# A layer norm behind the first output projection, three token chunks on one core: the next chunk's first output block is moved ahead of a chunk's last one, with its rounded copy, the sums of squares and one weight split moved to match

## The chip, the cores and the metric

One core of a Trainium2 chip runs the whole kernel. The metric is the time of one execution on the device in microseconds (us); lower is better. Five engines run side by side, each with its own instruction stream: the tensor engine (PE in the rows; PEld are its weight loads), the vector engine (DVE), the scalar engine (ACT), GpSimd (POOL) and the sync engine, which only issues transfers (SP). They are held together by semaphores alone: an instruction waits until a counter has reached a number.

## The reference, cut to what matters

```python
h = x @ w_in + b_in                                   # conv branch (u), pool branch (p)
mix = jnp.concatenate([o_conv, o_pool], axis=-1) @ w_out
x = layer_norm(DN_ALPHA * x + mix, ln1_g, ln1_b)      # the change is here
x = layer_norm(DN_ALPHA * x + cross_attn(x, mem_k, mem_v, xq_w, xo_w), ln2_g, ln2_b)
f = jnp.square(jax.nn.relu(x @ w1 + b1)) @ w2 + b2
x = layer_norm(DN_ALPHA * x + f, ln3_g, ln3_b)

def layer_norm(x, g, b):
    mu = jnp.mean(xf, axis=-1, keepdims=True)
    var = jnp.mean(jnp.square(xf - mu), axis=-1, keepdims=True)
    return ((xf - mu) * lax.rsqrt(var + LN_EPS)) * g + b
```

There are 1024 prompt tokens and 32 sample tokens, 1056 in all, and the model is 1024 wide.

## The kernel before

**Layout.** Features lie on the 128 partitions, tokens run along the free axis. The 1024 features are 8 blocks j of 128; the 1056 tokens are 3 chunks c of 384, 384 and 288 columns. Each f32 product is made of three rounded products (high x high, low x high, high x low; lines 806 to 808), so every weight and every activation must be split first: a rounded copy (high) and the remainder (low). A weight slab is 128x1024 and holds two output blocks of the projection here ("E2", slabs 32 to 35) or one of the query projection behind it ("XQ", slabs 36 to 43).

**The stretch of the change.** `E2` is the half of `w_out` that multiplies the conv branch. For each chunk c the tensor engine makes the 8 output blocks j = 2*turn + m (`half_chunk`, 12 matmuls of the chunk's width). Block j of chunk c goes to bank 3m+c and is added to the residual x by `join` on the vector engine. The norm works with a pivot: the first block of a chunk, once joined, is copied rounded into `first_round` on the scalar engine (`first`, line 1545), and minus the sum of its features over 128 is added by one matmul (line 931) at the end of every later block, and by a matmul of its own (line 1033) for the first block; line 2077 adds the latter. So block j = 1 of a chunk can't be finished before `first_round` of that chunk is there.

**The statistics.** As blocks are joined, the vector engine adds them up (`add`, line 2087), the scalar engine squares them (`square`, line 1551) and GpSimd adds the squares (`squares_added`, line 666). `ln_stats(1, c)` (lines 1003 and 1016; for the last chunk also 1005 and 1018) turns both sums into mean and mean square on the tensor engine. Those of chunks 0 and 1 stand behind block j = 2 of the next chunk, those of chunk 2 behind the first slab of XQ. Then the vector engine subtracts the mean (`centre`, 1992), takes a reciprocal (`invert`, 2002) and multiplies (`scale`, 2009); the scalar engine applies gain and bias and makes the high copy (`affine`, 1596 and 1600); GpSimd makes the low one (`ln_low`, 673). XQ's first two slabs are walked by chunks: (c0, slab 36), statistics of chunk 2, (c0, slab 37), (c1, 36), (c1, 37), (c2, 36), (c2, 37), and each matmul with slab 36 waits for the low copy of its block.

**Who sets the order.** Each engine's order is the order of the code in its block; nothing is scheduled. On the vector engine the joins of one chunk are interleaved by hand with the norm of the chunk before (`blocks`, `centre`, `invert`, `scale` in `ln_1`). On GpSimd the same stretch holds, in order: the sums of squares of chunks 0 and 1, four low copies of chunk 0, two sums of chunk 2, the split of slab 36 (lines 471 and 473), two sums, the other four low copies of chunk 0, the split of slab 37, the last two sums of chunk 2, the low copies of chunks 1 and 2. `used` counts finished E2 slabs and `split_done` split ones.

Of the kernel before, what the change touches and what calls it, by code (L numbers as in the profile page):

```python
# [8 lines left out]
NB = D // P  # L9
# [6 lines left out]
PB = 4  # L16
# [12 lines left out]
CHUNKS = ((0, 384), (384, 768), (768, 1056))  # L29
# [16 lines left out]
MEM_SLABS = S_E1 - S_K  # L46
# [75 lines left out]
def decoder_step(nc, hidden, xT, memT, slabs, pool_w, params, consts, conv_state, pool_state, dec_kv,  # L122
# [94 lines left out]
    def sem(name):  # L217
        if name not in sems:
            sems[name] = ctx.enter_context(nc.semaphore(name))
        return sems[name]  # L220
# [235 lines left out]
    def _(pool):  # L456
# [227 lines left out]
        ln_low(1, 0, 4)  # L684
        split(37, 1, 18, MEM_SLABS, freed=S_E2 + 2)
        squares_added(2, 5, 7)
        ln_low(1, 1)
        ln_low(1, 2)
# [109 lines left out]
    def _(pe):  # L798
# [221 lines left out]

        for c, (a, z) in enumerate(CHUNKS):
            for turn in range(4):
                if c == 0:
                    pe.wait_ge(split_done, S_E2 + turn + 1)
                slots = (wh, wl) if turn < 2 else (out_high, out_low)
                for m in range(2):
                    if turn == 0 and m == 1:
                        pe.wait_ge(sem("minus_set"), 1)
                    half_chunk("E2", turn % 2, turn, 0, m, c, PB + 1 if c == turn == m == 0 else None, slots, turn + m > 0)
                    if turn == 0 and m == 1:  # L1030
                        b = 6 + c % 2
                        take(b, FREED["C1"][b] + c // 2)
                        pe.matmul(ps[b][:, 0:z - a], minus128[:], first_round[:, a:z], start=True, stop=True).then_inc(full[b], 1)
                    if c and turn == 1 and m == 0:
                        ln_stats(1, c - 1)

# [308 lines left out]
    def _(act):  # L1345
# [182 lines left out]
        def out_high_half(n):  # L1528

            slot, high = n % 2, wh if n < S_E2 + 2 else out_high  # L1530
            act.wait_ge(sem(f"raw_in{slot}"), 16 * (n // 2 + 1 - MEM_SLABS // 4))
            act.wait_ge(used, S_E2)
            act.copy(high[:, slot, :], raw[:, slot, :]).then_inc(sem("out_w_high"), 1)
# [4 lines left out]
        def ln_1():  # L1538
# [18 lines left out]
            out_high_half(S_E2 + 3)  # L1557
            square(0, 3, NB)
            for c in (1, 2):
                first(c)  # L1560
                square(c, 0, 3)
                mean_square(c - 1)
                std(c - 1)
                square(c, 3, 5 if c == 1 else NB)
                affine(c - 1, 0)
                if c == 1:
                    square(c, 5, 7)
                affine(c - 1, 1)
                if c == 1:
                    square(c, 7, NB)  # L1570
            mean_square(2)
            std(2)
# [283 lines left out]
    def _(dve):  # L1856
# [204 lines left out]
        def ln_1():  # L2061
# [3 lines left out]
            def join(j, c):  # L2065
# [7 lines left out]
                dve.wait_ge(free[b], FREED["E2"][b] + turn + 1)  # L2073
                if j == 0:
                    b = 6 + c % 2
                    dve.wait_ge(full[b], FILLED["C1"][b] + c // 2 + 1)
                    tt(xf[:, 0, a:z], xf[:, 0, a:z], ps[b][:, 0:z - a], ALU.add).then_inc(sem("row_joined"), 1)
                else:
                    dve.sem_inc(sem("row_joined"), 1)

            def add(j, c):
# [11 lines left out]
            def blocks(c, lo, hi):  # L2093
                for j in range(lo, hi):
                    join(j, c)
                    if 0 < j < ROWS[c]:
                        add(j, c)

            blocks(0, 0, NB)
            blocks(1, 0, 3)  # L2100
# [7 lines left out]
            centre(0, 1)  # L2108
            blocks(1, 6, 7)
            scale(0, 1)  # L2110
            blocks(1, 7, NB)
# [458 lines left out]
```

## Time and profile before

| | us |
|---|---|
| median of 3 runs | 1407.75 (1407.72 to 1407.93) |
| profiled execution | 1407.99 |
| its span | 1406.2 |
| tensor engine busy in the span | 1336.0 (95%) |
| vector engine busy | 884.3 (63%) |
| GpSimd busy | 788.6 (56%) |
| scalar engine busy | 429.9 (31%) |

The span is the part of the profiled execution between its first and last instruction; 1.8 us lie around it. The shares are means over stages with different limits: what one stage waits for is read from its own stretch of the trace, here 296 to 385 us. In the rows further down, a time in square brackets is idle time of the engine just before the instruction, with what ended it; ends of matmuls are modelled, so their starts are read.

### The profile page before, as it was taken

How to read it: one execution, taken by the hardware profiler on the slowest of the kernel's cores; microseconds unless marked ns; L12 is line 12 of the kernel's file. 1: busy time of each engine (PE TensorE's matmuls, PEld its weight loads, DVE VectorE, ACT ScalarE, POOL GpSimd, SP SyncE). 2: the span in 40 equal slices, each digit the busy share in tenths (PEclk: the TensorE clock that was granted, in tenths of full speed). 3: DMA queues.
4: the chain of work that ended last, by engine and by line, in shares of the span. 5: the costliest groups of instructions: out<-in, count | busy, mean ns of one | idle time of the engine just before them, and what ended most of it. 6: DMA issues, size and time to landing. Idle time of an engine off the chain costs nothing.

```text
span 1406.2 us, 21849 instructions
## 1 busy us (share of the span) xinstructions
PE 1336.0 (95%) x8744; PEld 1289.2 (92%) x8744; DVE 884.3 (63%) x1034; ACT 429.9 (31%) x818; POOL 788.6 (56%) x579
## 2 busy tenths in 40 slices
PE   6999989998899999989999999999999999978996
PEld 6999978798899978989999999999999999968995
DVE  5899994457512752486663256234389999966767
ACT  4222432235512531154111131112243344411233
POOL 3476987445832714639233355333268999875522
PEclk9999999989999999999999999999999999998998
DMA  8223442110111265201323422333333222362112
GB/s 252 68 49 70 120 136 76 30 45 9 30 53 31 97 243 204 80 8 46 106 91 114 130 91 91 91 106 137 122 138 122 108 79 74 123 261 85 52 46 79
DMA packets 59018, 136.91 MB, mean 97 GB/s; under 512 B 21568, under 2 KB 27968, under 8 KB 56512
## 3 DMA queue, kind: packets, MB, share of 16 engines
q1 hardware_dynamic: 49184, 132.99, 29.0%
q10 hardware_dynamic: 9760, 2.93, 0.8%
q8 instruction: 47, 0.77, 0.2%
q14 instruction: 27, 0.22, 0.1%
HBM read 107.02 MB, written 28.88 MB: 97 GB/s over the span
## 4 chain that ended last, share of the span: by engine, by line
PE 62%; DVE 22%; POOL 7%; issue 4%; DMA 3%; ACT 2%; SPq 0%; DVEq 0%; ACTq 0%; POOLq 0%
PE bank L806 19%; PE bank L807 19%; PE bank L808 19%; DVE bank L1875 11%; POOL w_low L755 3%; DVE ffn_sum L2365 1%; DVE form_low L2337 1%; DMA w_raw<-slabs_in 1%; POOL x_low L673 1%; DVE weight_sums L2353 1%; DVE product_sums L2365 1%; POOL form_low L748 1%; DVE x_low L1862 1%; DVE form_full L2331 1%; PE bank L969 1%
## 5 line engine op out<-in xcount | busy, mean ns | idle before, releaser
L806 PE MATMUL bank<-x_high,w_high 128*128 128x384 f32 (+1 forms) x1200 | 391.0, 326 | 13.7 <-POOL w_low L473 11.5
L807 PE MATMUL bank<-x_low,w_high 128*128 128x384 f32 (+1 forms) x1200 | 388.1, 323 | 0.0
L808 PE MATMUL bank<-x_high,w_low 128*128 128x384 f32 (+1 forms) x1200 | 387.5, 323 | 0.0
L806 PEld LDWEIGHTS bank<-x_high,w_high 128*128 128x128 f32 x1200 | 226.1, 188 | 14.7 <-POOL w_low L473 10.4
L471 POOL TENSOR_TENSOR w_high<-w_raw,ones 128x1024 fp32r<-128x1024 f32 x51 | 97.5, 1911 | 249.5 <-issue 130.5
L807 PEld LDWEIGHTS bank<-x_low,w_high 128*128 128x128 f32 x1200 | 226.2, 188 | 0.1
L808 PEld LDWEIGHTS bank<-x_high,w_low 128*128 128x128 f32 x1200 | 226.0, 188 | 0.0
L2392 DVE TENSOR_TENSOR relu<-relu 128x384 f32<-128x384 f32 (+1 forms) x96 | 95.9, 1003 | 194.4 <-ACT relu L1787 194.4
L806 PE MATMUL bank<-form_high,w_high 128*128 128x264 f32 x672 | 194.6, 290 | 15.6 <-DVE ffn_sum L2365 9.2
L807 PE MATMUL bank<-form_low,w_high 128*128 128x264 f32 x672 | 193.4, 288 | 0.0
L808 PE MATMUL bank<-form_high,w_low 128*128 128x264 f32 x672 | 192.3, 286 | 0.0
L1875 DVE SCALAR_TENSOR_TENSOR bank<-mix_full,params,bank 128x1024 f32<-128x1024 f32 x116 | 149.6, 1290 | 4.5 <-DVE mix L1902 0.5
L806 PEld LDWEIGHTS bank<-form_high,w_high 128*128 128x128 f32 x672 | 128.3, 191 | 17.6 <-issue 13.3
L1787 ACT ACTIVATE relu<-bank,params 128x384 f32<-128x384 f32 (+1 forms) x96 | 52.9, 555 | 278.4 <-PE bank L808 278.4
L473 POOL TENSOR_TENSOR w_low<-w_raw,w_high 128x1024 fp32r<-128x1024 f32 x51 | 126.7, 2484 | 4.0
L808 PEld LDWEIGHTS bank<-form_high,w_low 128*128 128x128 f32 x672 | 128.6, 191 | 0.0
L807 PEld LDWEIGHTS bank<-form_low,w_high 128*128 128x128 f32 x672 | 128.4, 191 | 0.0
L755 POOL TENSOR_TENSOR w_low<-w_raw,w_high 128x256 fp32r<-128x256 f32 x96 | 88.6, 939 | 34.4 <-ACT w_high L1779 34.3
L806 PE MATMUL bank<-mix,w_high 128*128 128x384 f32 (+1 forms) x272 | 94.2, 346 | 10.4 <-DMA mix<-hidden 4.1
L807 PE MATMUL bank<-mix,w_high 128*128 128x384 f32 (+1 forms) x272 | 92.9, 341 | 0.0
L808 PE MATMUL bank<-mix,w_low 128*128 128x384 f32 (+1 forms) x272 | 92.1, 339 | 0.0
L755 POOL TENSOR_TENSOR w_low<-weight_sums,w_high 128x256 fp32r<-128x256 f32 x72 | 74.0, 1040 | 26.2 <-ACT w_high L1779 26.2
(280 smaller groups left out, 2701.0 us busy)
## 6 DMA issues: line engine op xcount, KB each, us to landing
w_raw<-slabs_in SPq DMA_DIRECT2D x110, 512.0 KB, 3.8
dec_kv<-dec_kv_in SPq DMA_DIRECT2D x16, 1024.0 KB, 5.4
hidden<-relu SPq DMA_DIRECT2D x24, 528.0 KB, 5.3
form_full<-hidden SPq DMA_DIRECT2D x24, 528.0 KB, 6.4
mix<-hidden SPq DMA_DIRECT2D x16, 528.0 KB, 9.2
hidden<-relu_low SPq DMA_DIRECT2D x8, 528.0 KB, 3.9
hidden<-unit_high SPq DMA_DIRECT2D x8, 528.0 KB, 4.9
scratch<-slabs_in SPq DMA_DIRECT2D x8, 512.0 KB, 3.9
```

What stands on the lines that cost most here:

```text
L471: pool.tensor_tensor(high[:, slot, :], raw[:, p, :], one, ALU.mult).then_inc(high_done, 1)
L473: pool.tensor_tensor(low[:, slot, :], raw[:, p, :], high[:, slot, :].bitcast(f32), ALU.subtract).then_inc(split_done, 1)
L673: pool.tensor_tensor(xl[:, j, a:z], xf[:, j, a:z], xh[:, j, a:z].bitcast(f32), ALU.subtract)\
L748: pool.tensor_tensor(forms_low[G % 2][:, i], f, forms_high[G % 2][:, i].bitcast(f32), ALU.subtract)\
L755: pool.tensor_tensor(wl_forms[:, f % 8, :], weight_source(U, i), wh_forms[:, f % 8, :].bitcast(f32), ALU.subtract)\
L806: pe.matmul(out, w_high, x_high, start=first, stop=False)
L807: pe.matmul(out, w_high, x_low, start=False, stop=False)
L808: return pe.matmul(out, w_low, x_high, start=False, stop=last)
L1787: act.activation(relu[:, p, a:z], ps[b][:, 0:z - a], ACT.Relu, bias=col("b1", j)).then_inc(free[b], 1)
L1875: return stt(out, u, w, conv_sum, ALU.mult, ALU.add)
L2365: tt(out, out, y, ALU.add).then_inc(sem("st_added"), 1)
L2392: tt(relu[:, p, a:z], relu[:, p, a:z], relu[:, p, a:z], ALU.mult).then_inc(sem("square"), 1)
```

## The change

1. Tensor engine: block j = 0 of chunk 1 is made between blocks 6 and 7 of chunk 0, and block 0 of chunk 2 between blocks 6 and 7 of chunk 1. The number of matmuls is the same.
2. Vector engine: the join of that block moves with it, ahead of block 7's (for chunk 2 also ahead of the last `scale` of chunk 0); adding the pivot's share to block 0 stays where it was, now as `shift_first`.
3. Scalar engine: `first(1)` moves ahead of the eighth square of chunk 0, `first(2)` ahead of the second half of chunk 0's `affine`.
4. Slab 37's rounded copy moves from GpSimd (line 471) to the scalar engine, among the squares of chunk 2; GpSimd keeps the low half and does it after the last two sums of squares of chunk 2 instead of before them.

```diff
@@ -682,8 +682,10 @@
         split(36, 0, 18, MEM_SLABS, freed=S_E2 + 1)
         squares_added(2, 3, 5)
         ln_low(1, 0, 4)
-        split(37, 1, 18, MEM_SLABS, freed=S_E2 + 2)
         squares_added(2, 5, 7)
+        pool.wait_ge(sem("out_w_high"), 4)
+        pool.sem_inc(high_done, 1)
+        pool.tensor_tensor(wl[:, 1, :], raw[:, 1, :], wh[:, 1, :].bitcast(f32), ALU.subtract).then_inc(split_done, 1)
         ln_low(1, 1)
         ln_low(1, 2)
         splits(38, 44)
@@ -1018,21 +1020,29 @@
                 last = pe.matmul(ps[3 + c][:, 0:z - a], inv64, last_square, start=False, stop=True)
             last.then_inc(full[3 + c], 1)
 
-        for c, (a, z) in enumerate(CHUNKS):
+        def out_block(c, turn, m):
+
+            a, z = CHUNKS[c]
+            if c == m == 0:
+                pe.wait_ge(split_done, S_E2 + turn + 1)
+            if turn == 0 and m == 1:
+                pe.wait_ge(sem("minus_set"), 1)
+            half_chunk("E2", turn % 2, turn, 0, m, c, PB + 1 if c == turn == m == 0 else None,
+                       (wh, wl) if turn < 2 else (out_high, out_low), turn + m > 0)
+            if turn == 0 and m == 1:
+                b = 6 + c % 2
+                take(b, FREED["C1"][b] + c // 2)
+                pe.matmul(ps[b][:, 0:z - a], minus128[:], first_round[:, a:z], start=True, stop=True).then_inc(full[b], 1)
+            if c and turn == 1 and m == 0:
+                ln_stats(1, c - 1)
+
+        for c in range(3):
             for turn in range(4):
-                if c == 0:
-                    pe.wait_ge(split_done, S_E2 + turn + 1)
-                slots = (wh, wl) if turn < 2 else (out_high, out_low)
                 for m in range(2):
-                    if turn == 0 and m == 1:
-                        pe.wait_ge(sem("minus_set"), 1)
-                    half_chunk("E2", turn % 2, turn, 0, m, c, PB + 1 if c == turn == m == 0 else None, slots, turn + m > 0)
-                    if turn == 0 and m == 1:
-                        b = 6 + c % 2
-                        take(b, FREED["C1"][b] + c // 2)
-                        pe.matmul(ps[b][:, 0:z - a], minus128[:], first_round[:, a:z], start=True, stop=True).then_inc(full[b], 1)
-                    if c and turn == 1 and m == 0:
-                        ln_stats(1, c - 1)
+                    if turn + m or c == 0:
+                        out_block(c, turn, m)
+                    if c < 2 and turn == 3 and m == 0:
+                        out_block(c + 1, 0, 0)
 
         def x_normed(n):
             def ready(c, k):
@@ -1527,9 +1537,9 @@
 
         def out_high_half(n):
 
-            slot, high = n % 2, wh if n < S_E2 + 2 else out_high
+            slot, high = n % 2, out_high if S_E2 + 2 <= n < S_XQ else wh
             act.wait_ge(sem(f"raw_in{slot}"), 16 * (n // 2 + 1 - MEM_SLABS // 4))
-            act.wait_ge(used, S_E2)
+            act.wait_ge(used, S_E2 if n < S_XQ else S_E2 + 2)
             act.copy(high[:, slot, :], raw[:, slot, :]).then_inc(sem("out_w_high"), 1)
 
         out_high_half(S_E2 + 1)
@@ -1555,19 +1565,25 @@
             first(0)
             square(0, 0, 3)
             out_high_half(S_E2 + 3)
-            square(0, 3, NB)
+            square(0, 3, 7)
+            first(1)
+            square(0, 7, NB)
             for c in (1, 2):
-                first(c)
                 square(c, 0, 3)
                 mean_square(c - 1)
                 std(c - 1)
-                square(c, 3, 5 if c == 1 else NB)
-                affine(c - 1, 0)
+                square(c, 3, 5)
                 if c == 1:
+                    affine(0, 0)
                     square(c, 5, 7)
-                affine(c - 1, 1)
-                if c == 1:
+                    first(2)
+                    affine(0, 1)
                     square(c, 7, NB)
+                else:
+                    out_high_half(S_XQ + 1)
+                    square(c, 5, NB)
+                    affine(1, 0)
+                    affine(1, 1)
             mean_square(2)
             std(2)
             affine(2, 0)
@@ -2071,12 +2087,14 @@
                     dve.wait_ge(full[b], FILLED["E2"][b] + turn + 1)
                 tt(xf[:, j, a:z], xf[:, j, a:z], ps[b][:, 0:z - a], ALU.add).then_inc(free[b], 1)
                 dve.wait_ge(free[b], FREED["E2"][b] + turn + 1)
-                if j == 0:
-                    b = 6 + c % 2
-                    dve.wait_ge(full[b], FILLED["C1"][b] + c // 2 + 1)
-                    tt(xf[:, 0, a:z], xf[:, 0, a:z], ps[b][:, 0:z - a], ALU.add).then_inc(sem("row_joined"), 1)
-                else:
+                if j:
                     dve.sem_inc(sem("row_joined"), 1)
+
+            def shift_first(c):
+                a, z = CHUNKS[c]
+                b = 6 + c % 2
+                dve.wait_ge(full[b], FILLED["C1"][b] + c // 2 + 1)
+                tt(xf[:, 0, a:z], xf[:, 0, a:z], ps[b][:, 0:z - a], ALU.add).then_inc(sem("row_joined"), 1)
 
             def add(j, c):
                 a, z = CHUNKS[c]
@@ -2092,11 +2110,17 @@
 
             def blocks(c, lo, hi):
                 for j in range(lo, hi):
+                    if j == 0:
+                        shift_first(c)
+                        continue
                     join(j, c)
                     if 0 < j < ROWS[c]:
                         add(j, c)
 
-            blocks(0, 0, NB)
+            join(0, 0)
+            blocks(0, 0, 7)
+            join(0, 1)
+            blocks(0, 7, NB)
             blocks(1, 0, 3)
             variance(0)
             centre(0, 0)
@@ -2107,6 +2131,7 @@
             blocks(1, 5, 6)
             centre(0, 1)
             blocks(1, 6, 7)
+            join(0, 2)
             scale(0, 1)
             blocks(1, 7, NB)
             blocks(2, 0, 3)
```

The first place is the scalar engine, at chunk 0's gain and bias. Before, `affine(0, 1)`, the eighth square and the rounded copy:

```order
L1551 ACTIVATE squares<-x_full 128x384 x2
L1596 ACTIVATE x_full<-x_full,params 128x384 x2
L1600 CAST x_high<-x_full 128x384
L1596 ACTIVATE x_full<-x_full,params 128x384
L1600 CAST x_high<-x_full 128x384
L1596 ACTIVATE x_full<-x_full,params 128x384
L1600 CAST x_high<-x_full 128x384 x2
L1551 ACTIVATE squares<-x_full 128x384
L1545 CAST first_round<-x_full 128x288
```

The same place now:

```order
L1561 ACTIVATE squares<-x_full 128x384 x2
L1555 CAST first_round<-x_full 128x288
L1612 ACTIVATE x_full<-x_full,params 128x384 x2
L1616 CAST x_high<-x_full 128x384
L1612 ACTIVATE x_full<-x_full,params 128x384
L1616 CAST x_high<-x_full 128x384
L1612 ACTIVATE x_full<-x_full,params 128x384
L1616 CAST x_high<-x_full 128x384 x2
L1561 ACTIVATE squares<-x_full 128x384
```

The copy of chunk 2's first block has moved ahead of eight instructions; the eighth square of chunk 1 has not moved.

The second place is the vector engine, between the mean of chunk 0 being taken off its second half and the last join of chunk 1. Before:

```order
L1992 TENSOR_TENSOR x_full<-x_full,bank 128x4x384
L2072 TENSOR_TENSOR x_full<-x_full,bank 128x384
L2087 TENSOR_TENSOR bank<-bank,x_full 128x384
L2009 TENSOR_TENSOR x_full<-x_full,bank 128x2x384 x2
L2072 TENSOR_TENSOR x_full<-x_full,bank 128x384
L2087 TENSOR_TENSOR scratch<-bank,x_full 128x384
L2072 TENSOR_TENSOR x_full<-x_full,bank 128x288
```

Now:

```order
L2008 TENSOR_TENSOR x_full<-x_full,bank 128x4x384
L2088 TENSOR_TENSOR x_full<-x_full,bank 128x384
L2105 TENSOR_TENSOR bank<-bank,x_full 128x384
L2088 TENSOR_TENSOR x_full<-x_full,bank 128x288
L2025 TENSOR_TENSOR x_full<-x_full,bank 128x2x384 x2
L2088 TENSOR_TENSOR x_full<-x_full,bank 128x384
L2105 TENSOR_TENSOR scratch<-bank,x_full 128x384
```

The 288 wide join of chunk 2 has moved ahead of the two multiplications of `scale(0, 1)`.

The third place is GpSimd, from the second pair of chunk 2's squares on. Before:

```order
L666 TENSOR_TENSOR scratch<-scratch,squares 128x288 x2
L673 TENSOR_TENSOR x_low<-x_full,x_high 128x384 x4
L471 TENSOR_TENSOR w_high<-w_raw,ones 128x1024
L473 TENSOR_TENSOR w_low<-w_raw,w_high 128x1024
L666 TENSOR_TENSOR scratch<-scratch,squares 128x288 x2
L673 TENSOR_TENSOR x_low<-x_full,x_high 128x384 x8
```

Now:

```order
L666 TENSOR_TENSOR scratch<-scratch,squares 128x288 x2
L673 TENSOR_TENSOR x_low<-x_full,x_high 128x384 x4
L666 TENSOR_TENSOR scratch<-scratch,squares 128x288 x2
L688 TENSOR_TENSOR w_low<-w_raw,w_high 128x1024
L673 TENSOR_TENSOR x_low<-x_full,x_high 128x384 x8
```

The last pair of squares has moved ahead of slab 37's split, and the rounding of that slab (line 471) has left the engine.

## Rows read from the trace of the kernel before

**Rows 1.** Where the tensor engine waited, 285 to 400 us: engine, releaser, us, times, longest.

```profile
PE bank L931 <- ACT first_round L1545: 3.8, 1, 3.8
PE bank L1016 <- issue: 2.6, 1, 2.6
PE bank L806 <- POOL w_low L473: 1.5, 1, 1.5
```

**Rows 2.** Timeline, scalar engine: start, duration, line, operation, count, idle before and releaser.

```profile
333.63 1.31 ACT L1596 ACTIVATE x_full<-x_full,params 128x384 f32<-128x384 f32 x2 [0.99 <-DVE x_full L2009]
...
337.68 0.52 ACT L1551 ACTIVATE squares<-x_full 128x384 f32<-128x384 f32 x1
338.11 0.41 ACT L1545 CAST first_round<-x_full 128x288 fp32r<-128x288 f32 x1
...
364.74 0.40 ACT L1581 ACTIVATE scratch<-bank 128x288 f32<-128x288 f32 x1
```

**Rows 3.** Timeline, vector engine, 332 to 356 us.

```profile
332.65 1.81 DVE L2009 TENSOR_TENSOR x_full<-x_full,bank 128x768 f32<-128x768 f32 x2
...
346.41 0.45 DVE L2072 TENSOR_TENSOR x_full<-x_full,bank 128x288 f32<-128x288 f32 x1 [1.19 <-PE bank L931]
347.08 0.47 DVE L2087 TENSOR_TENSOR bank<-bank,x_full 128x288 f32<-128x288 f32 x1 [0.21 <-DVEq L2079]
...
355.65 1.82 DVE L2009 TENSOR_TENSOR x_full<-x_full,bank 128x768 f32<-128x768 f32 x2
```

**Rows 4.** Timeline, GpSimd engine, 339 to 378 us.

```profile
339.23 4.11 POOL L673 TENSOR_TENSOR x_low<-x_full,x_high 128x384 fp32r<-128x384 f32 x4
343.30 1.74 POOL L666 TENSOR_TENSOR scratch<-scratch,squares 128x288 f32<-128x288 f32 x2
344.99 1.90 POOL L471 TENSOR_TENSOR w_high<-w_raw,ones 128x1024 fp32r<-128x1024 f32 x1
...
349.32 1.77 POOL L666 TENSOR_TENSOR scratch<-scratch,squares 128x288 f32<-128x288 f32 x2
351.06 3.93 POOL L673 TENSOR_TENSOR x_low<-x_full,x_high 128x384 fp32r<-128x384 f32 x4
354.96 1.89 POOL L471 TENSOR_TENSOR w_high<-w_raw,ones 128x1024 fp32r<-128x1024 f32 x1
356.92 2.38 POOL L473 TENSOR_TENSOR w_low<-w_raw,w_high 128x1024 fp32r<-128x1024 f32 x1
359.26 1.74 POOL L666 TENSOR_TENSOR scratch<-scratch,squares 128x288 f32<-128x288 f32 x2
360.95 7.80 POOL L673 TENSOR_TENSOR x_low<-x_full,x_high 128x384 fp32r<-128x384 f32 x8
371.20 6.71 POOL L673 TENSOR_TENSOR x_low<-x_full,x_high 128x288 fp32r<-128x288 f32 x8 [2.45 <-ACT x_high L1600]
```

**Rows 5.** Timeline, tensor engine, single matmuls.

```profile
328.25 0.34 PE L931 MATMUL bank<-first_round,minus 128*128 128x384 f32 x1
...
367.97 0.34 PE L806 MATMUL bank<-x_high,w_high 128*128 128x384 f32 x1
...
376.40 0.29 PE L806 MATMUL bank<-x_high,w_high 128*128 128x288 f32 x1
...
379.59 0.30 PE L806 MATMUL bank<-x_high,w_high 128*128 128x288 f32 x1
```

**Rows 6.** Chain of work that ended last, in order: start, us, what.

```profile
342.54 1.28 PE bank L1003 x2
...
361.10 1.30 PE bank L1016 x2
362.40 0.96 PE bank L1018 x2
```

**Rows 7.** Busy time by stretch: us, per engine busy (x), granted clock, DMA share, GB/s.

```profile
338.50:344.40 5.90, 5.83 (x20) 4.96 (x20) 2.77 (x5) 1.82 (x5) 5.76 (x7) 0.53 0.00 0
361.10:364.60 3.50, 3.50 (x9) 2.93 (x10) 0.00 (x0) 3.50 (x8) 3.50 (x4) 0.52 0.30 117
```

## The prediction

> **What bounds the kernel now.** The tensor engine, so a change can only give back time in which it waits or runs at its low clock. I read the waits of the tensor engine first, in the stretch that the change touches, then the chain of work that ended last through it, then the timelines of the engines that release it, then the granted clock. The reader is to see this in each.
>
> The waits name three places [rows 1]. The first, 3.8 us, is before the pivot matmul of block 1 of chunk 2: the rounded copy `first_round` is not there. The scalar engine's timeline tells why [rows 2]: it starts `affine(0, 1)` at 333.63, goes on to the eighth square at 337.68, and only then copies, at 338.11. The second, 2.6 us, is before line 1016 of chunk 2's statistics; its releaser reads "issue", but the instruction waits for the last of chunk 2's sums of squares, and GpSimd finishes those at 360.95, where its next work starts [rows 4]. The chain resumes at 361.10 [rows 6]. The third, 1.5 us, is for the split of slab 38, which starts when the tensor engine is through with (c2, slab 36).
>
> The clock adds to the first two. Behind them the granted clock is 0.53 for 5.9 us and 0.52 for 3.5 us [rows 7], that is 1.2 instead of 2.4 GHz: nearly the whole of both stretches. The engine had been idle before both. So the first wait costs 3.8 us and up to 2.9, the second 2.6 and about 1.7. Some 11 us in this stretch are not work. What the change gives back of them is decided by who is late next.
>
> **Part by part.** Widths first. 48 matmuls of 384 columns lie between 367.97 and 376.40 [rows 5]: 0.176 each, 2.3 for a block of 12 with its pivot matmul, 4.2 for a slab and chunk of 24. 24 of 288 columns lie between 376.40 and 379.59: 0.133 each, 1.6 for 12 of them, 3.2 for 24. At the low clock 12 of 288 with the pivot take 3.1 (13 x 288 / 1.2 GHz).
>
> *Chunk 0 to chunk 1.* No wait of the tensor engine is here now, and the block that is pulled forward does not alter when the statistics of chunk 0 are reached. Block 7 of chunk 0 comes 12 x 0.176 = 2.1 us later; its join, square and sum follow in some 2.5 us (0.6, 0.5 and 1.0, scaled from [rows 2 to 4], and the releases between), and the statistics stand 4.4 us behind it on the tensor engine (two blocks, 2.1 + 2.3). Cost: nothing, the cover is the 1.9 us that are left.
>
> *The copy for chunk 2.* The new join on the vector engine stands right ahead of `scale(0, 1)`, which starts at 332.65 [rows 3]. It starts there, lasts 0.45 and holds back what follows for 0.67, as a join of this width does between 346.41 and 347.08. The copy can start at 333.2 and is there at 333.6. The tensor engine gets to the pivot matmul at 328.25 + 0.2 + 1.6 + 2.3 + 1.6 = 333.9 [rows 5]. The 3.8 us go. The margin is 0.3, but nothing hangs on it, as the next step shows.
>
> *What is late next.* `scale(0, 1)` is 0.67 later, so `affine(0, 1)` starts at 334.3 and the eighth square at 338.35, and GpSimd starts its first low copies at 339.23 + 0.67 = 339.9 instead of 339.23 [rows 4]. Line 1016 of chunk 1's statistics waits for the sum in front of these. The tensor engine is there at about 337.3 (block 2 is done at 336.0; line 1003 waits for the vector engine's last sum, which comes 0.67 + 1.8 + 1.4 after 332.65, at 336.5, and takes 0.65), and now waits there until 340.05, the 0.15 being the release as from 360.95 to 361.10. So the first wait is not removed but moved behind three blocks of work. It is some 2.7 us, with 0.6 in front of line 1003. I expect the clock to fall there too, since little work stands between 336.0 and 340.05, as before the first row of [rows 7].
>
> *GpSimd as the bound.* From 339.9 on it has no gap, and its order alone gives these ends [rows 4]. Four low copies 4.07: 343.97. Two sums 1.69: 345.66. Slab 36: 344.99 to 349.32 is 4.33: 349.99. Two sums 1.74: 351.73. Four low copies 3.90: 355.63. Two sums 1.69: 357.32. Low half of slab 37, 356.92 to 359.26, 2.34: 359.66. Eight low copies 7.80: 367.46. So the sums that line 1016 of chunk 2 needs are there at 357.3 instead of 360.95, and slab 37 is ready at 359.7 instead of 359.26.
>
> *The tensor engine over it.* In (c0, slab 36) it is paced by the low copies and ends 0.6 after the last: 356.2. The statistics, four groups of 0.48 (half of the 0.96 at the low clock in [rows 6]): 357.2, a wait of 0.2, 358.4. It waits 1.4 for slab 37 and starts it at 359.8. Before, it started it at 363.36, where line 1018 ended, at the low clock. Then 4.2 + 4.2 + 4.2 bring it to 372.4 (the low copies of chunk 1, ready at 367.46, just fit: its last product starts at 367.7), and (c2, slab 36) would end at 375.6.
>
> *The last chunk's norm.* Those matmuls need the low copies of chunk 2, which start at 371.20 with the scalar engine as the releaser [rows 4]. Its chain begins with the join of block 3 at 346.41, goes without a gap on the vector engine to `scale(1, 0)` at 355.65 [rows 3], then through both halves of `affine(1, ...)` to the mean square at 364.74 [rows 2]. Only the first link waits for the tensor engine. With the clock low from 340.05, line 1016 takes 1.28 as line 1003 does in [rows 6], block 3 its 3.1, and the join starts at 344.6, 1.8 earlier; the low copies end at 371.20 + 6.71 - 1.8 = 376.1 and (c2, slab 36) at 376.6. Where the clock falls some tenths into line 1016, or rises before block 3 ends, the join is up to 2.3 earlier and the end is 376.1. Before it is 379.59. The gain is 3.0 to 3.5 us; I take 3.3, the middle.
>
> *The rounded copy on the scalar engine.* A cast of 128x1024 is not in the rows. The copy of 288 columns takes 0.41 and that of 384 of a square 0.52, which gives about 1.1 for 1024; between 0.5 (no gain from length) and 1.9 (GpSimd's time for it, line 471). It stands behind the fifth square, after which the scalar engine waits for the vector engine's reciprocal, and what is queued behind it, three squares and `affine(1, 0)`, is not due before that. At either bound it costs nothing. It waits for two finished E2 slabs, the second of them being block 3 of chunk 2, which stands ahead of that square anyhow.
>
> *Everything after.* The split of slab 38 starts when (c2, slab 36) ends, so the 1.5 us wait stays as it is, 3.3 earlier, and the stages behind are released by the tensor engine. Sum: 1407.99 of the profiled execution less 3.3 is 1404.7. The median shown is 0.24 below the profiled execution, so the forecast is 1404.5.
>
> **A rule on the clock.** The rows show two low stretches, 5.9 and 3.5 us, behind two idle times [rows 7]. The Trainium skill, TensorE: Matmul & The Clock Gate, Part 1: The HAM clock gate, says that the gate looks at the engine in time slots of its own that do not follow the kernel, and that the same kernel shows 6, 11 or 14 slow matmuls depending on how they fall. The trace agrees as far as its two stretches differ in length. By the rows alone the moved wait is followed by a low clock and the sum is 3.0 to 3.5; by the rule it may also be followed by none, which is the second rival, or the shorter waits at 357 to 360 may catch one, which is the first.
>
> **The rivals.**
> - *The clock falls once more before slab 37.* From 352 to 359.8 the tensor engine works and waits by turns (0.45 of every 0.98 us, then 0.2, then 1.4). For it: a third of that stretch is idle. Against it: no low clock follows the 1.5 us wait, alone of the three. Low for 3.5 us it loses 1.75, and (c2, slab 36) ends at 377.4: gain 2.2, 1405.6. Low for 5.9 it loses 3.0: gain 1.0, 1406.8.
> - *The clock stays high at 340.* Then block 3 ends by 342.4, chunk 2's norm is early, and the tensor engine itself sets the end, 375.6: gain 4.0, 1403.8. For it: the idle time is broken by line 1003. Against it: 2.6 us were enough the other time.
> - *The gain is lost behind the stretch*, to a transfer or a wait that comes at its own time: up to 3.3, so 1404.5 to 1407.8. For it speaks that the kernel has later waits for transfers; against it that those are issued on counters that the tensor engine drives.
> - *Slower.* Place: slab 36 and 37 of chunks 0 and 1, 353 to 376. If the tensor engine's work by turns holds it at the low clock there, the statistics take 3.8 instead of 1.9 (360.1), and each slab and chunk of 24 takes 7.7 instead of 4.2: 367.8, 375.5. Back at full speed it would end at 382.9, 3.3 later than now: 1411.1. The point from which it decides is a low clock until 368; a stretch of 15 us has no like in the rows. The stretches seen give the first rival instead.
> - *The change doesn't do what it says*, if `first_round` still comes late. The statistics wait until 340.05 in any case with 1.7 us of work in front, so a copy at 337 would cost nothing.
>
> **How the numbers follow.** The forecast has 0.48, the clock staying high 0.18, the second low stretch 0.22, the loss behind 0.08, slower 0.04. The last rival has no price of its own. Range 1403.3 to 1406.4: it takes in the forecast, the high clock at 4.0 with half a us beside it, and the first rival but for its longer stretch. 0.2%, 2.8 us, is about what a measurement of this kernel can tell from no change; the gain of 3.3 is just above it. Faster by more: the forecast and the high clock nearly whole, little of the rest, 0.66. Within: 0.30. Slower: 0.04.
>
> **What would show it.** The wait before the pivot matmul of block 1 of chunk 2 is gone, and one of about 2.7 us stands before line 1018, the old 1016, of chunk 1's statistics. Chunk 2's statistics wait under 0.5. The first product with slab 37 starts near 359.8, released by line 688. GpSimd has no gap from 339.9 to 367. (c2, slab 36) ends near 376. The prediction is wrong if GpSimd's sequence has gaps, if a low clock follows 357, or if the wait for slab 38 grows over 1.5.

## The result, and the profile after

| | before | changed |
|---|---|---|
| median, first comparison | 1408.13 us (1407.72 to 1409.59, 6 executions) | 1402.51 (1402.13 to 1404.06, 6) |
| ratio to before, with its 95% interval | | 0.996 (0.9947 to 0.9973) |
| profiled execution, and its span | 1407.99, 1406.2 | 1404.06, 1402.3 |

The changed kernel is faster by 5.6 us by the ratio, 3.8 to 7.5 by its interval. Forecast were 3.3 us, to 1404.5, in a range that ended at 1403.3; 1402.51 lies below it. The two profiled executions differ by only 3.9.

The waits of the tensor engine after, 285 to 400 us (engine, line, releaser: us in total, times, longest), against [rows 1]:

```profile
PE bank L1018 <- ACT squares L1561: 2.4, 1, 2.4
PE bank L808 <- POOL w_low L473: 1.5, 1, 1.5
PE bank L808 <- POOL w_low L688: 1.1, 1, 1.1
PE bank L808 <- POOL x_low L673: 0.5, 3, 0.2
PE bank L1005 <- DVE scratch L2105: 0.5, 1, 0.5
```

The 3.8 us for the rounded copy are gone and so are the 2.6 before chunk 2's statistics. In their place stand 2.4 before line 1018 of chunk 1's statistics, 1.1 for slab 37 and 0.5 twice. The wait for slab 38 is what it was.

The scalar engine after, timeline, against [rows 2]:

```profile
333.32 0.43 ACT L1555 CAST first_round<-x_full 128x288 fp32r<-128x288 f32 x1 [0.49 <-DVE x_full L2088]
334.31 1.31 ACT L1612 ACTIVATE x_full<-x_full,params 128x384 f32<-128x384 f32 x2 [0.56 <-DVE x_full L2025]
...
338.36 0.52 ACT L1561 ACTIVATE squares<-x_full 128x384 f32<-128x384 f32 x1
...
347.86 1.03 ACT L1543 CAST w_high<-w_raw 128x1024 fp32r<-128x1024 f32 x1
```

The rounded copy comes 4.8 us earlier, the eighth square 0.68 later, and the cast of a weight slab takes 1.03.

GpSimd after, timeline, against [rows 4]:

```profile
339.91 3.88 POOL L673 TENSOR_TENSOR x_low<-x_full,x_high 128x384 fp32r<-128x384 f32 x4
...
345.47 1.90 POOL L471 TENSOR_TENSOR w_high<-w_raw,ones 128x1024 fp32r<-128x1024 f32 x1
...
355.42 1.77 POOL L666 TENSOR_TENSOR scratch<-scratch,squares 128x288 f32<-128x288 f32 x2
357.14 2.37 POOL L688 TENSOR_TENSOR w_low<-w_raw,w_high 128x1024 fp32r<-128x1024 f32 x1
359.46 7.84 POOL L673 TENSOR_TENSOR x_low<-x_full,x_high 128x384 fp32r<-128x384 f32 x8
369.06 6.69 POOL L673 TENSOR_TENSOR x_low<-x_full,x_high 128x288 fp32r<-128x288 f32 x8 [1.76 <-ACT x_high L1616]
```

It runs without a gap from 339.91 to 367.3. The last low copies start at 369.06 instead of 371.20.

The tensor engine after, single matmuls of the timeline, against [rows 5]:

```profile
334.12 0.30 PE L933 MATMUL bank<-first_round,minus 128*128 128x288 f32 x1
...
340.05 1.62 PE L1018 MATMUL bank<-scratch,consts 128*128 128x384 f32 x2 [2.45 <-ACT squares L1561]
...
359.56 0.44 PE L808 MATMUL bank<-x_high,w_high 128*128 128x384 f32 x1 [1.07 <-POOL w_low L688]
...
376.31 0.29 PE L808 MATMUL bank<-x_high,w_high 128*128 128x288 f32 x1
...
381.13 0.43 PE L808 MATMUL bank<-x_high,w_high 128*128 128x384 f32 x1 [1.46 <-POOL w_low L473]
```

And the last one in the trace of before, the first product with slab 38:

```profile
384.41 0.43 PE L806 MATMUL bank<-x_high,w_high 128*128 128x384 f32 x1 [1.46 <-POOL w_low L473]
```

The first product of (c2, slab 37) comes at 376.31 instead of 379.59, and slab 38 at 381.13 instead of 384.41: 3.3 earlier. The first pivot matmul, ahead of all of this, was 0.2 later in this execution (296.93 against 296.75), so the stretch itself gave 3.5.

Granted clock by stretch, after (us, busy per engine, granted clock third from the end), against [rows 7]:

```profile
340.00:343.40 3.40, 3.35 (x11) 2.77 (x12) 0.57 (x1) 0.80 (x2) 3.40 (x4) 0.50 0.00 0
359.60:363.00 3.40, 3.40 (x19) 3.40 (x20) 0.00 (x0) 3.40 (x8) 3.40 (x4) 1.00 0.49 154
```

One low stretch of 3.4 us is left of the 5.9 and 3.5 before, and slab 37 starts at 2.4 GHz.

**Where the rest of the difference is.** The table gives three times in us, read at the same places in every trace, from the starts of matmuls. a is from the first pivot matmul to the first product with slab 38, the stretch of the change. b is from the first decode score to the first product with a kept slab (`w_keep`), code that the change doesn't touch. c is from slab 38 to the last matmuls of the kernel, and holds b. The last column is the ratio to before from timed executions.

| trace | a | b | c | ratio (95%) |
|---|---|---|---|---|
| before, three traces | 87.7, 87.6, 87.6 | 54.7, 54.5, 54.7 | 1009.4, 1009.8, 1009.4 | 0.9998 (0.9986 to 1.0009), 1.0004 (0.9993 to 1.0015) |
| changed, three traces | 84.2, 83.9, 84.3 | 52.9, 53.0, 53.0 | 1008.7, 1007.8, 1006.7 | 0.996 (0.9947 to 0.9973), 0.9972 (0.9962 to 0.9983), 0.9975 (0.9966 to 0.9985) |
| order_only | 89.1 | 53.0 | 1007.6 | 1.0008 (0.9998 to 1.0018) |
| split_only | 86.6 | 52.9 | 1007.6 | 0.9986 (0.9978 to 0.9995) |
| both_highs | 84.2 | 53.0 | 1005.6 | 0.9969 (0.9958 to 0.998) |
| early_eighth, early_again | 80.8, 80.8 | 53.0, 53.1 | 1006.9, 1006.2 | 0.9957 (0.9942 to 0.9971), 0.9938 (0.9919 to 0.9958) |
| before_late1 | 90.2 | 53.1 | 1009.7 | 1.0016 (1.0006 to 1.0025) |
| after_late2 | 86.1 | 52.9 | 1009.6 | 1.0004 (0.9995 to 1.0014) |
| after_late3 | 88.0 | 54.6 | 1011.9 | 1.0007 (0.9997 to 1.0018) |

a repeats within 0.4 us in the three traces of each of the two kernels. It gives the change 3.5 us (means 87.6 and 84.1). Behind it the three traces of the changed kernel take 1.8 us less than the three of before (means 1009.5 and 1007.7). Most of that is b; c alone differs by 2.0 us among the three traces of the changed kernel.

### The profile page after: what moved, and what is told of

The parts are those of the page before. It is cut to its first block, busy times and chain, and to the rows that moved or that the text cites. A ratio compares the mean times of both kernels' runs of the same rounds, so it can differ in the third digit from the quotient of the medians.

```text
span 1402.3 us, 21849 instructions
## 1 busy us (share of the span) xinstructions
PE 1334.8 (95%) x8744; PEld 1287.5 (92%) x8744; DVE 884.3 (63%) x1034; ACT 431.3 (31%) x819; POOL 784.7 (56%) x578
## 4 chain that ended last, share of the span: by engine, by line
PE 59%; DVE 23%; POOL 7%; issue 4%; DMA 3%; ACT 3%; SPq 0%; DVEq 0%; ACTq 0%; POOLq 0%
PE bank L808 19%; PE bank L809 18%; PE bank L810 18%; DVE bank L1891 11%; POOL w_low L757 3%; POOL x_low L673 1%; DVE ffn_sum L2390 1%; DVE weight_sums L2378 1%; DMA w_raw<-slabs_in 1%; ACT x_full L1612 1%; DVE form_low L2362 1%; DVE form_full L2356 1%; DVE product_sums L2390 1%; POOL form_low L750 1%; DVE bank L2018 1%
```

## The experiments

**The kernel before and the changed kernel again.** No edit; two more comparisons and two more traces each.

> The kernel before once more, unchanged, for a second trace of it. Theory A (the gain is made in the stretch of the first norm and handed on one for one): the trace agrees with the first one after 400 us within 0.5 us everywhere. Theory B (what stands behind the stretch takes more or less time depending on where its waits and low clock stretches fall): the two traces of the same code differ from each other by 0.5 us or more somewhere behind 400 us. Ratio 1.000.

> The changed kernel once more, unchanged. Theory A: 3.5 us faster than before in every stage from 380 us on and at the end, ratio 0.9975. Theory B: 3.5 us faster up to 500 us and 4 to 6 us at the end, ratio 0.9957 to 0.997, with the difference made behind 500 us at a different clock or a different wait.

> The changed kernel a third time, for its gain over many more executions: the first two comparisons gave 5.6 and 3.9 us, with intervals of 1.8 and 1.5. Theory A (3.5 us from the stretch and nothing else; single executions of one program differ by several us for reasons ahead of and behind it): the new comparison lies at 3.5, the three together within 3.5 +- 1. Theory B (1 to 2 us more behind the stretch, because of the change): 5 us, and the decode scores are followed by full clock in this trace again.

> The kernel before a third time, for a third trace. From the first product with slab 38 to the end it took 1009.4 and 1009.8 us in two traces, 1007.6 to 1008.7 in four traces of changed kernels; 1.7 of that lies in the decode scores, where a low clock followed a 1.4 to 1.7 us wait for keys in both traces of before and in none of the other four. Theory A (chance of the execution): this one may show 52.9 us between the first decode score and the first product with a kept slab. Theory B (caused by the program or by its timing): 54.5 again. Ratio 1.000.

Measured: the ratios and traces above. Single executions spread far more than the first three showed. Before ran between 1403.25 and 1410.46 us in 33 executions of the first of these comparisons, the changed kernel between 1399.96 and 1404.77 in nine. The first two traces of before are 1.7 us apart, but not where theory B said: the first pivot matmul comes at 296.75 in one and at 295.06 in the other, ahead of everything discussed here, and at 295.1 to 295.3 or 296.5 to 296.9 in all the others. Counted from there, the places of the table agree within 0.5 us to the end. Times of two traces are therefore compared below from the first pivot matmul on. The later two comparisons of the changed kernel give 3.9 and 3.5 us. All three, weighted by their intervals, give 4.1, with 0.9 to either side: the 3.5 of the stretch lie inside.

What theory B said of the clock behind 500 us held in the traces. This is the wait for decode keys in before and after, and the granted clock behind it. Before, timeline and stretches:

```profile
511.49 1.93 PE L1103 MATMUL bank<-dec_kv,dec_q 128*32 128x256 f32 x16 [1.68 <-DMA dec_kv<-dec_kv_in]
...
511.50:514.50 3.00, 3.00 (x21) 1.73 (x22) 0.00 (x0) 0.00 (x0) 0.00 (x0) 0.50 0.59 221
```

After:

```profile
507.83 1.07 PE L1113 MATMUL bank<-dec_kv,dec_q 128*32 128x256 f32 x16 [1.32 <-DMA dec_kv<-dec_kv_in]
...
507.90:511.30 3.40, 3.40 (x36) 2.82 (x37) 0.11 (x1) 0.59 (x1) 0.00 (x0) 1.00 0.90 306
```

The same scores ran at 1.2 GHz in one and at 2.4 in the other, 21 matmuls in 3.0 us against 36 in 3.4. The low clock was there in three of three traces of before, and in none of the three of the changed kernel. The length of the wait doesn't decide it: it was 1.38 us in the second trace of before, with the low clock, and 1.41 in two of the changed kernel, without.

Three traces each are few, and the timed executions say how often this happens, since the mean granted clock of each is on record: 0.9791 of full speed in 111 of before, 0.9819 in 27 of the changed kernel. Low being half of full, that is 58.6 and 50.7 us at the low clock, 7.9 less with 1.3 to either side. In the stretch each of the three traces of the changed kernel has 6.8 less (3.4 in place of 10.2). That leaves 1.1, with the same 1.3, for all that stands behind, where the traces show 3.4 less at the decode scores alone. So the average pair of executions differs there by less than the three pairs of traces.

**The two halves of the change apart.** `order_only` undoes item 4:

```diff
-        squares_added(2, 5, 7)
-        pool.wait_ge(sem("out_w_high"), 4)
-        pool.sem_inc(high_done, 1)
-        pool.tensor_tensor(wl[:, 1, :], raw[:, 1, :], wh[:, 1, :].bitcast(f32), ALU.subtract).then_inc(split_done, 1)
+        split(37, 1, 18, MEM_SLABS, freed=S_E2 + 2)
+        squares_added(2, 5, 7)
...
-                    out_high_half(S_XQ + 1)
```

> The new order of blocks, joins and rounded copies alone; slab 37 is split on GpSimd ahead of the last two sums of squares, as before. If GpSimd is the bound of the stretch: its sequence ends the sums of chunk 2 at 361.6 (0.7 later than before), line 1016's wait grows to about 4 us and the first product with slab 37 comes near 364; time within 1 us of before, from 0.7 us slower to 0.5 faster, although the 3.8 us wait for the first rounded copy is gone. If the tensor engine's own waits were the bound: 2 us or more faster.

`split_only` makes the same edit in the other direction in the kernel before, with the cast behind the fifth square of chunk 2.

> The split of slab 37 alone: rounded copy on the scalar engine, low half on GpSimd behind the last two sums of squares; blocks in the order of before. If GpSimd is the bound: no wait before line 1016 of chunk 2, the first product with slab 37 near 359.4, then held by the low copies of chunk 2, whose chain has not moved (end of (c2, slab 36) near 378.4 instead of 379.6): 1.2 us faster. If the two halves of the change add up, order_only and this one together give the 3.3 of the stretch; I expect them not to, 0.5 against 3.3.

Measured for `order_only`: the ratio is 1.0008, from 0.3 us faster to 2.5 slower, which can't be told from no change; in its one trace the stretch is 1.5 us longer. Its waits on the tensor engine, 285 to 400 us:

```profile
PE bank L1016 <- issue: 4.3, 1, 4.3
PE bank L1016 <- ACT squares L1559: 2.5, 1, 2.5
```

and GpSimd's timeline in it:

```profile
353.70 1.90 POOL L471 TENSOR_TENSOR w_high<-w_raw,ones 128x1024 fp32r<-128x1024 f32 x1
355.68 2.37 POOL L473 TENSOR_TENSOR w_low<-w_raw,w_high 128x1024 fp32r<-128x1024 f32 x1
358.00 1.74 POOL L666 TENSOR_TENSOR scratch<-scratch,squares 128x288 f32<-128x288 f32 x2
359.68 7.77 POOL L673 TENSOR_TENSOR x_low<-x_full,x_high 128x384 fp32r<-128x384 f32 x8
```

The wait of 3.8 us for the rounded copy is gone here too, and it is worth nothing: GpSimd finishes the last sums at 359.68, which from the first pivot matmul on is 0.2 us later than in before (64.4 and 64.2), and the tensor engine, sooner at line 1016, waits 4.3 us there instead of 2.6. So in this order the stretch is bound by GpSimd's sequence. The other 1.3 us of the longer stretch is the clock: it was low from 359.1 to 365.9, twice as long as in before. The runs with added work, further down, show that the order of before can have it too.

`split_only` gave 2.0 us (0.7 to 3.1) by the ratio and 1.0 in the stretch, with 1.2 expected; it still has the 3.8 us wait for the copy. By the traces the halves give -1.5 (-0.2 without the longer low clock) and +1.0 apart and +3.5 together: the order makes the tensor engine early, the split makes GpSimd early enough to use it.

**Is GpSimd still the bound in the changed kernel?** `both_highs` casts slab 36 on the scalar engine too:

```diff
-        split(36, 0, 18, MEM_SLABS, freed=S_E2 + 1)
+        pool.wait_ge(sem("out_w_high"), 4)
+        pool.sem_inc(high_done, 1)
+        pool.tensor_tensor(wl[:, 0, :], raw[:, 0, :], wh[:, 0, :].bitcast(f32), ALU.subtract).then_inc(split_done, 1)
...
                 std(c - 1)
+                if c == 2:
+                    out_high_half(S_XQ)
```

> The changed kernel with slab 36's rounded copy on the scalar engine too (behind the root of chunk 1's variance), which takes 1.9 us out of GpSimd's gapless sequence. If GpSimd sets the end of the stretch: the first product with slab 37 comes 1.9 earlier and so does slab 38, 1.9 faster than the changed kernel. If the norm of chunk 2 on the vector and scalar engines sets it, as the prediction's sum has it: slab 37 starts 1.9 earlier, but the low copies of chunk 2 still begin at the same time and (c2, slab 36) ends within 0.3 of where it does; no gain over the changed kernel.

Measured: the stretch is 84.2, as in the changed kernel, and the ratios overlap (0.9969 with 0.9958 to 0.998 against 0.9972 and 0.9975). GpSimd in it, timeline:

```profile
357.16 7.87 POOL L673 TENSOR_TENSOR x_low<-x_full,x_high 128x384 fp32r<-128x384 f32 x8
368.78 6.68 POOL L673 TENSOR_TENSOR x_low<-x_full,x_high 128x288 fp32r<-128x288 f32 x8 [3.74 <-ACT x_high L1620]
```

Slab 37 was ready 2.0 us earlier (60.5 instead of 62.5 from the first pivot matmul), and the time was spent waiting 3.74 instead of 1.76 us for the scalar engine. The end of the stretch is set by the norm of chunk 2 on the vector and scalar engines, as the prediction's sum had it.

**Removing the wait that came in its place.** `early_eighth` changes the changed kernel at four places:

```diff
             join(0, 2)
-            scale(0, 1)
             blocks(1, 7, NB)
+            scale(0, 1)
...
                     first(2)
-                    affine(0, 1)
                     square(c, 7, NB)
+                    affine(0, 1)
...
+                if c == 2:
+                    mean_square(c - 1)
                 square(c, 0, 3)
-                mean_square(c - 1)
+                if c == 1:
+                    mean_square(c - 1)
...
-        squares_added(2, 1, 3)
         split(36, 0, 18, MEM_SLABS, freed=S_E2 + 1)
-        squares_added(2, 3, 5)
+        squares_added(2, 1, 5)
```

> The changed kernel with the wait that took the first one's place removed: chunk 1's eighth join and square go ahead of scale(0, 1) and affine(0, 1), chunk 1's mean square ahead of chunk 2's squares, and GpSimd splits slab 36 before the first sums of chunk 2. No wait before line 1018 of chunk 1's statistics and no low clock behind it; GpSimd's sequence starts 4.3 us earlier; the variance of chunk 1 comes 1.5 earlier. By the chain of chunk 2's norm (c2, slab 36) ends 1.5 earlier: 1.5 faster than the changed kernel. By GpSimd's sequence alone it would be 3 to 4 faster; by the tensor engine's removed wait 2.4 and more.

> The version with chunk 1's eighth join and square moved ahead, unchanged, because its first comparison had only six executions (0.9957, 0.9942 to 0.9971). Its stretch was 3.4 us shorter than the changed kernel's, twice what I had expected. Theory A: 6.9 us faster than before, ratio 0.9951. If part of the gain of the stretch is given back behind it by chance of the clock: 0.9955 to 0.9965.

Measured: 0.9957 and 0.9938, 6.1 and 8.7 us faster than before; the stretch was 80.8 twice, 3.3 shorter than the changed kernel's where I had expected 1.5. The vector engine in it, timeline:

```profile
340.29 0.57 DVE L2003 TENSOR_TENSOR bank<-bank,scratch 128x384 f32<-128x384 f32 x1 [0.31 <-ACT scratch L1599]
340.76 0.44 DVE L2090 TENSOR_TENSOR x_full<-x_full,bank 128x288 f32<-128x288 f32 x1
```

The same two in the changed kernel:

```profile
341.70 0.57 DVE L2001 TENSOR_TENSOR bank<-bank,scratch 128x384 f32<-128x384 f32 x1 [2.46 <-PE bank L1018]
344.26 0.45 DVE L2088 TENSOR_TENSOR x_full<-x_full,bank 128x288 f32<-128x288 f32 x1 [1.99 <-PE bank L933]
```

The variance (the first line of each pair) came 1.3 earlier from the first pivot matmul on, near the 1.5 expected. But the join of block 3 (the second line), the first link of chunk 2's chain, came 3.4 earlier, because the tensor engine made block 3 without the wait and at full clock; there is no low clock in this stretch of the trace any more. I had counted the first link by the variance in front of it instead of by the block it waits for. This version is faster than both kernels.

**Is the gain behind the stretch a matter of when things fall?** Three kernels add work on GpSimd ahead of slab 38's split, in this form (512 columns in the kernel before; 1024, or 1024 and 768, in the changed one):

```diff
+        pool.wait_ge(sem("raw_in0"), 16 * (19 + 1 - MEM_SLABS // 4))
+        pool.wait_ge(used, S_XQ + 1)
+        own.link(pool.tensor_tensor(wh[:, 0, 0:512], raw[:, 0, 0:512], ones[:].broadcast_to([P, 512]), ALU.mult))
         splits(38, 44)
```

> The kernel before with 0.95 us of work added on GpSimd ahead of the split of slab 38 (half of its rounding done twice), which the tensor engine waits for. Theory A (what lies behind the stretch is handed on one for one): everything from slab 38 on is 1.0 later, 1.0 us slower. Theory B (whether a low clock follows the wait for the decode keys depends on the moment at which the wait falls, and the change moved that moment): the low clock behind the first decode scores, there in all three traces of before, is gone, 1.7 us given back for 1.0 spent: the first product with a kept slab comes 0.7 earlier than before although slab 38 came 1.0 later.

> The changed kernel with 2.0 us added in the same way (all of slab 38's rounding done twice). Theory A: 2.0 slower than the changed kernel. Theory B: the wait for the decode keys falls as it does in before, the low clock comes back behind it, and the first product with a kept slab is 3.7 later than in the changed kernel.

> The changed kernel with 3.5 us added in the same way, as much as the change gains in the stretch, so slab 38 starts where it does before. Theory A: the gain is used up, time equal to before, and the decode scores cost what they do in before. Theory B: no low clock behind the decode scores, as in the changed kernel, and about 1.7 us faster than before from there on, although slab 38 starts at the same time in both. If it is the place of slab 38 in the program alone that counts (and not what happened to the clock ahead of it), the low clock is there.

Measured: the wait for slab 38 grew by 1.4, 2.3 and 3.8 us. In `before_late1` the low clock behind the decode scores is gone, b 53.1, as theory B said. But its longer wait brought one at slab 38, and in all the kernel is 2.3 us slower (0.8 to 3.5). Part of its longer stretch is not the added work at all. Granted clock in `before_late1`, ahead of the place where work was added:

```profile
358.70:365.50 6.80, 5.75 (x16) 5.20 (x17) 2.60 (x3) 4.58 (x10) 6.66 (x9) 0.50 0.23 77
```

The program up to there is that of before, whose clock was low here for half as long [rows 7] and for longer around 340, where the engine was idle for part of it. As a result (c2, slab 36) was through 84.0 us after the first pivot matmul, against 82.8 in all three traces of before. So the stretch of before itself can take 1.2 us more in another execution, its low clock falling as it fell in `order_only`, and the gain of 3.5 is that of the traces at hand and not of every execution. `after_late2` has no low clock behind the decode scores where theory B wanted one; `after_late3` has one where it wanted none. Granted clock in `after_late3`:

```profile
382.60:386.00 3.40, 2.86 (x9) 2.86 (x10) 0.00 (x0) 0.00 (x0) 3.32 (x3) 0.50 0.52 141
512.30:515.70 3.40, 3.40 (x19) 3.20 (x16) 0.00 (x0) 0.23 (x1) 0.00 (x0) 0.50 0.84 284
```

So in traces shifted by 1 to 4 us the low clock at the decode scores was on or off, in code that is the same and behind waits of 1.3 to 1.7 us. Each of these is one trace, and the clock ahead of the added work differed between executions too, so chance of the execution is not excluded as the switch. Which shift does which I could not foretell, since each added wait also brings a low clock of its own at slab 38, and what follows depends on that one too. Theory A, one for one, falls as well: the 2.3 and 3.8 us of longer wait made the changed kernel about 4.7 and 5.1 us slower (1.0004 and 1.0007 against 0.997 for the changed kernel). Here a wait cost more than its length, by what the clock took behind it.

## Why the prediction was right and wrong

*What bounds, and the wait moved.* Right. The copy was there at 333.8 (said 333.6), the tensor engine passed the pivot matmul at 334.12 (333.9) without a wait, and waited 2.45 us before line 1018 until 340.05 (2.7, until 340.05), with 0.45 before line 1005 (0.6). That the times meet to the hundredth is in part luck: this execution came 0.18 later to the first pivot matmul than the trace they were added to, and the new join held back `scale(0, 1)` by 0.5 and not 0.67.

*GpSimd's sequence.* Right to 0.2, or 0.4 without the later start: 339.91, 355.42 and 359.46 stand where 339.9, 355.63 and 359.66 were forecast. `order_only` shows that removing the copy's wait alone brings nothing while slab 37's rounding is still on GpSimd.

*The tensor engine over it.* Slab 37 started at 359.56 after 1.07 (said 359.8 after 1.4). No low clock followed, so the first rival did not come. The tensor engine was paced by chunk 0's low copies, as described, with waits of twice 0.2; the third of the 0.2 in the waits is in (c2, slab 36).

*The last chunk's norm.* Right. The low copies started at 369.06 (said 368.9 to 369.4), and (c2, slab 36) ended at 376.31 (376.1 to 376.6), 3.5 us earlier than in before from the first pivot matmul on. `both_highs` shows that this chain and not GpSimd ends the stretch.

*The clock at 340.* It fell at 340 and rose at 343.4, as the forecast took it, so the second rival did not come.

*The scalar engine's cast.* 1.03 us, estimated at 1.1, hidden.

*Everything after, and the sum.* Here the prediction failed. The step was "the stages behind are released by the tensor engine. Sum: 1407.99 of the profiled execution less 3.3", with its "The median shown is 0.24 below". 1402.51 lies 2.0 below the forecast, and two terms of this step account for it.

The first is the time of before. The sum took 1407.75, a median of three executions, and the range was built from the stretch's unknowns alone. Executions of before differ by up to 9 us (1401.69 to 1410.46), and 111 later ones have a mean of 1406.6: the term was 1.2 too high. The changed kernel's first six were no exception, as all 27 of it have a mean of 1402.5.

The second is the gain, 4.1 by all three comparisons instead of 3.3. The stretch gave 3.5, so 0.2 of that is there, and the other 0.6, with 0.9 to either side, stands beside it. The prediction had put any gain behind the stretch at nothing, and the rival that I priced there let the gain be lost and gave nothing for one being made. The three traces of the changed kernel do save 1.8 us there, 1.6 of it in the decode scores, whose clock was low in every trace of before and in none of after. But by the ratios and by the granted clock of the timed executions the average is nearer to a third of that, and can't be told from nothing. That the shift of the change causes it is not shown: the low clock there was on in some traces and off in others, and which way it went was not foretold in two of three trials. The 5.6 of the first comparison is for the rest the spread of the executions, its six of before having a median of 1408.13.

*The rule on the clock.* The Trainium skill, TensorE: Matmul & The Clock Gate, Part 1, says that the gate's time slots do not follow the kernel. The traces bear it out at the decode scores, where equal waits were followed by either clock. The prediction used it only for the stretch of the change and not for the thousand us behind, where the traces show it too.

## What to carry to other kernels

When a wait goes, look for the engine whose sequence has no gap behind it: here the tensor engine's largest wait was worth nothing until 1.9 us had been taken from GpSimd and its last sums moved forward, and after that only the next chain, which begins with the first block behind the moved wait, counted. Low clock stretches behind later waits came and went between traces, each worth about 1.6 us here, so the range needs that on both sides. And take the time of before from many executions, and several comparisons, before reading a gain of 0.3%: three executions put before 1.2 us too high, and three comparisons of the same pair gave 0.25, 0.28 and 0.40%.

## What the runs showed of the hardware

The vector engine's first sum of chunk 2 adds two tensors that both lie in SBUF (line 2087 before, 2105 after, 2107 in `early_eighth`). It took 1.03 us in before, while GpSimd made low copies:

```profile
340.50 1.03 DVE L2087 TENSOR_TENSOR bank<-x_full 128x288 f32<-128x288 f32 x1
```

0.47 in the changed kernel, where GpSimd stood idle, and 1.35 in `early_eighth`, beside GpSimd again:

```profile
337.73 0.47 DVE L2105 TENSOR_TENSOR bank<-x_full 128x288 f32<-128x288 f32 x1
```

```profile
337.59 1.35 DVE L2107 TENSOR_TENSOR bank<-x_full 128x288 f32<-128x288 f32 x1
```

The four low copies beside it took 4.11 in before and 3.88 in the changed kernel. The Trainium skill, SBUF — State Buffer, Who interferes with whom, says that a vector instruction with two inputs in SBUF contends with a GpSimd instruction that reads SBUF; the rows agree, with a loss of 0.6 to 0.9 us on the vector engine and 0.2 on GpSimd. The joins, which read one input from PSUM, took 0.45 in all three.

A wait of 1.4 us was followed by a low clock in one trace and by the full clock in another, on the same matmuls (b in the table: 54.5 against 52.9 to 53.1). I had taken 1.5 us of idle time for too short to matter.
